# Remainders of weights written over the raw tiles in a transformer layer on eight cores

## The diff under test

The remainder is written over the raw tile it is made from, so the third ring goes. The front now has 4 raw slots and 3 rounded ones, the back 5 and 5, in the same memory. A load now waits until TensorE has used the unit that was in its slot. The points up to which ScalarE splits move with the slots. In GpSimd's `lo_of` the wait for a free slot goes.

```diff
-FRONT, BACK = (3, 2), (4, 3)
+FRONT, BACK = (4, 3), (5, 5)
+ON_POOL = 4
...
-    return kind == "down" or (kind, i) in (...) or U_BACK + BACK[1] + 1 <= u < U_FFN + BACK[1]
+    return kind == "down" or (kind, i) in (...) or U_BACK + ON_POOL <= u < U_FFN + 3
...
-        W_RAW, W_HI, W_LO = take(FRONT[0] * 1024), take(FRONT[1] * 1024), take(FRONT[1] * 1024)
+        W_RAW, W_HI = take(FRONT[0] * 1024), take(FRONT[1] * 1024)
...
-        B_HI, B_LO = B_RAW + BACK[0] * 1024, B_RAW + (BACK[0] + BACK[1]) * 1024
+        B_HI = B_RAW + BACK[0] * 1024
...
         def unit_lo(u, o=0, n=None):
-            back, _, s = ring(u)
-            return at_r((B_LO if back else W_LO) + s * 1024 + o, UNITS[u][2] if n is None else n)
+            back, r, _ = ring(u)
+            return at_r((B_RAW if back else W_RAW) + r * 1024 + o, UNITS[u][2] if n is None else n)
...
                 if u - first >= slots:
-                    sp.wait_ge(*lo_made(u - slots))
+                    sp.wait_ge(*weights_used(u - slots))
...
                 if (kind, i) in UNIT and job not in JOBS[:5]:
-                    split_to(min(UNIT[kind, i] + 2, U_BACK))
+                    split_to(min(UNIT[kind, i] + 3, U_BACK))
...
                 if st == 18:
-                    split_to(U_BACK + BACK[1])
+                    split_to(U_BACK + 3)
...
-            split_to(U_BACK + BACK[1] + 1)
+            split_to(U_BACK + 4)
...
-            split_to(U_FFN + BACK[1])
+            split_to(U_FFN + 4)
...
             for p in range(FK):
-                if p:
-                    split_to(UNIT["down", p - 1] + 1)
                 if p + 1 < FK:
                     split_to(UNIT["gu", 2 * p + 2] + 1)
...
                 copy(at_r(F_HI + p % 2 * OWN, OWN), at(GELU + p % 2 * OWN, OWN)).then_inc(S["f_hi"], 1)
+                split_to(UNIT["down", p] + 1)
...
             def lo_of(u):
 
                 pool.wait_ge(S["hi_split"], u + 1)
-                back, _, _ = ring(u)
-                slots = (BACK if back else FRONT)[1]
-                if u - (U_BACK if back else 0) >= slots:
-                    pool.wait_ge(*weights_used(u - slots))
                 tt(unit_lo(u), unit_raw(u), unit_hi(u).bitcast(F), ALU.subtract).then_inc(S["lo_pool"], 1)
```

More of the change, by code:

```diff
@@ L92 @@
 U_Z_END = UNIT["z", NX - 1] + 1
-FRONT, BACK = (3, 2), (4, 3)
+FRONT, BACK = (4, 3), (5, 5)
+ON_POOL = 4
 def ring(u):
-    (raws, splits), v = (FRONT, u) if u < U_BACK else (BACK, u - U_BACK)
-    return u >= U_BACK, v % raws, v % splits
+    (raws, his), v = (FRONT, u) if u < U_BACK else (BACK, u - U_BACK)
+    return u >= U_BACK, v % raws, v % his
 def lo_on_vector(u):
     kind, i, _ = UNITS[u]
-    return kind == "down" or (kind, i) in (("conv", 2), ("conv", X0 + 4), ("z", 2), ("z", 4), ("z", 6)) or U_BACK + BACK[1] + 1 <= u < U_FFN + BACK[1]
+    return kind == "down" or (kind, i) in (("conv", 2), ("conv", X0 + 4), ("z", 2), ("z", 4), ("z", 6)) or U_BACK + ON_POOL <= u < U_FFN + 3
 JOBS = [("conv", t, p) for p in range(3) for t in range(2)]
@@ L252, in encoder @@
         B_RAW = H_REGION + 24 * W
-        B_HI, B_LO = B_RAW + BACK[0] * 1024, B_RAW + (BACK[0] + BACK[1]) * 1024
-        assert B_LO + BACK[1] * 1024 <= H_REGION + 2 * KD * L
+        B_HI = B_RAW + BACK[0] * 1024
+        assert B_HI + BACK[1] * 1024 <= H_REGION + 2 * KD * L
         X1, OUTT, H2_HI, H2_LO = (X_REGION + i * KD * W for i in range(4))
@@ L1593, in _ @@
             mix_rest(11)
-            for u in range(U_BACK + BACK[1] + 1, U_FFN + BACK[1] - 1):
+            for u in range(U_BACK + ON_POOL, U_FFN + 2):
                 lo_of(u)
-                n = (u - U_BACK - BACK[1]) // 2
+                n = (u - U_BACK - ON_POOL + 1) // 2
                 if u % 2 == U_BACK % 2 and 1 <= n < NX - 1:
@@ L1645, in _ @@
                     added_squares()
-                    lo_of(U_FFN + BACK[1] - 1)
+                    lo_of(U_FFN + 2)
                     second_root()
@@ L1757, in _ @@
                     tt(at(SQS, W), at(SQS, W), at(SQS + W, W), ALU.add).then_inc(S["group_added"], 1)
-            for u in range(U_BACK, U_BACK + BACK[1] + 1):
+            for u in range(U_BACK, U_BACK + ON_POOL):
                 lo_of(u)
```

## The computation

```python
h = rms_norm(x, norm_mix_pre)
proj = h @ w_in                                  # 1024 x 4128: q, k, v, z, x/B/C, dt
attn = rms_norm(neighbourhood_attention(q, k, v, attn_rpb), attn_out_norm)
ssd = ssd_mixer(z, xbc, dt_raw, ...)             # conv, scan both ways, gate, norm
mix = jnp.concatenate([attn, ssd], axis=-1) @ w_out      # 1536 x 1024
x = x + rms_norm(mix, norm_mix_post)
h = rms_norm(x, norm_ffn_pre)
gate = depthwise_conv(h @ w_gate, ffn_conv_w, ffn_conv_b)
f = (jax.nn.gelu(gate, approximate=True) * (h @ w_up)) @ w_down   # 2816 wide
return x + rms_norm(f, norm_ffn_post)
```

## The kernel as it stood

| what | value |
|---|---|
| time, median of 3 runs (lowest, highest) | 700.36 us (690.27, 700.4) |
| profiled execution: time, span of its slowest core | 690.66 us, 688.9 us |
| spans of the 8 cores | 681.7 to 688.9 us |
| TensorE busy | 611.5 us (89%) |
| VectorE, ScalarE, GpSimd busy | 75%, 43%, 36% |
| TensorE busy, 140 to 210 us (input projection) | 70.00 of 70 us |
| TensorE busy, 440 to 475 us (output projection) | 30.17 of 35 us |
| TensorE busy, 500 to 600 us (feed-forward) | 97.88 of 100 us |
| DMA share in the same three stretches | 0.16, 0.62, 0.59 |
| chain that ended last | TensorE 47%, VectorE 32%, ScalarE 7%, DMA 4% |

### Profiler output for the unedited kernel

One profiled execution on the slowest core, in us unless ns is written; L12 is line 12 of the kernel. 1 busy time (PEld: TensorE's weight loads), 2 busy tenths in 40 slices (PEclk: granted clock), 3 DMA queues, 4 the chain that ended last, 5 costly groups with the idle time before them and its releaser, 6 DMA issues.

```text
span 688.9 us, 10324 instructions; the slowest of 8 cores (681.7 to 688.9 us)
## 1 busy us (share of the span) xinstructions
PE 611.5 (89%) x3996; PEld 546.3 (79%) x3996; DVE 513.3 (75%) x825; ACT 294.3 (43%) x519; POOL 250.5 (36%) x138
## 2 busy tenths in 40 slices
PE   1499899899997999998878986896889999999994
PEld 0289798799996999998854355896789999999993
DVE  1895965767867669669766666658888888888885
ACT  4533353433333343245345456455444444444433
POOL 2541412511421421413156233104255555555551
PEclk9999999999999999999999996898999999999998
DMA  8500112401113112112224223373345566655541
GB/s 230 178 31 1 61 62 78 119 31 52 62 52 76 37 52 71 43 52 93 91 85 126 74 71 115 98 211 98 122 156 181 178 178 173 184 181 181 183 153 61
DMA packets 29024, 73.75 MB, mean 107 GB/s; under 512 B 2544, under 2 KB 13616, under 8 KB 28976
## 3 DMA queue, kind: packets, MB, share of 16 engines
q1 hardware_dynamic: 25868, 70.96, 34.0%
q10 hardware_dynamic: 3108, 2.13, 1.1%
HBM read 72.00 MB, written 1.08 MB: 106 GB/s over the span
## 4 chain that ended last, share of the span: by engine, by line
PE 47%; DVE 32%; issue 7%; ACT 7%; DMA 4%; POOL 2%; SPq 1%; ACTq 0%; DVEq 0%; POOLq 0%
PE bank L501 11%; PE bank L503 11%; PE bank L502 11%; DVE working L1658 4%; DVE normalised_rounded L1268 4%; ACT normalised_rounded L937 3%; DVE working_rounded L1666 2%; DVE working L1293 2%; DMA weights<-w_proj 2%; DVE inputs L1280 2%; DVE working L1659 2%; PE bank L654 2%; DMA inputs<-x 1%; DVE working L1660 1%; PE bank L678 1%
## 5 line engine op out<-in xcount | busy, mean ns | idle before, releaser
L501 PE MATMUL bank<-normalised_rounded,weights_rounded 128*128 128x344 f32 (+4 forms) x480 | 158.8, 331 | 12.2 <-POOL weights_rounded L1697 5.1
L503 PE MATMUL bank<-normalised_rounded,weights_rounded 128*128 128x344 f32 (+4 forms) x480 | 154.9, 323 | 0.0
L502 PE MATMUL bank<-normalised_rounded,weights_rounded 128*128 128x344 f32 (+4 forms) x480 | 154.8, 323 | 0.0
L1697 POOL TENSOR_TENSOR normalised_rounded<-normalised,normalised_rounded 128x1024 fp32r<-128x1024 f32 (+1 forms) x45 | 106.7, 2374 | 108.5 <-ACT normalised_rounded L937 108.5
L1697 POOL TENSOR_TENSOR weights_rounded<-weights,weights_rounded 128x1024 fp32r<-128x1024 f32 x27 | 68.2, 2527 | 123.2 <-ACT weights_rounded L937 123.2
L501 PEld LDWEIGHTS bank<-normalised_rounded,weights_rounded 128*128 128x128 f32 x480 | 93.2, 194 | 17.4 <-issue 6.3
L501 PE MATMUL bank<-inputs_rounded,normalised_rounded 128*128 128x258 f32 (+1 forms) x336 | 97.2, 289 | 1.7 <-POOL normalised_rounded L1697 1.5
L937 ACT CAST normalised_rounded<-normalised 128x1024 fp32r<-128x1024 f32 (+1 forms) x82 | 81.8, 1003 | 38.9 <-PE bank L503 38.0
L502 PEld LDWEIGHTS bank<-normalised_rounded,weights_rounded 128*128 128x128 f32 x480 | 93.4, 194 | 2.8
L503 PEld LDWEIGHTS bank<-normalised_rounded,weights_rounded 128*128 128x128 f32 x480 | 93.1, 194 | 2.7
L503 PE MATMUL bank<-inputs_rounded,normalised_rounded 128*128 128x258 f32 (+1 forms) x336 | 94.5, 281 | 0.0
(11 more groups left out here) (232 smaller groups left out, 1200.8 us busy)
## 6 DMA issues: line engine op xcount, KB each, us to landing
normalised<-w_gu SPq DMA_DIRECT2D x44, 512.0 KB, 4.6
weights<-w_proj SPq DMA_DIRECT2D x32, 512.0 KB, 3.5
normalised<-w_down_rows SPq DMA_DIRECT2D x22, 512.0 KB, 3.5
normalised<-w_out_tiles SPq DMA_DIRECT2D x16, 384.0 KB, 4.1
inputs<-x SPq DMA_DIRECT2D x6, 688.0 KB, 12.4
working<-bias SPq DMA_DIRECT2D x16, 240.0 KB
working<-sums_by_head ACTq DMA_DIRECT2D x6, 346.7 KB
inputs<-x SPq DMA_DIRECT2D x1, 1032.0 KB, 6.1
```

The source lines that it names most:

```text
L501: mm(out, hi_w, hi, start=first, stop=False)
L502: mm(out, hi_w, lo, start=False, stop=False)
L503: return mm(out, lo_w, hi, start=False, stop=last)
L1697: tt(unit_lo(u), unit_raw(u), unit_hi(u).bitcast(F), ALU.subtract).then_inc(S["lo_pool"], 1)
```

## On the chip

Slower: a run takes 5.3% more time than it did.

The changed kernel took 728.15 us (median of 4 runs, 725.45 to 732.94), the kernel before 695.48 us beside it (690.27 to 700.4). The ratio is 1.0533 with a 95% interval of 1.0462 to 1.0604: the change makes the kernel 5% slower, and the forecast range ended at 702 us.

What follows compares the result with a forecast made beforehand. The prediction took TensorE to set the pace where the change acts. Its terms, -4 + 3.2 + 1.5 = +0.7 us on the profiled 690.66, gave about 691.4 us; the likeliest median was put at 692 us, range 685 to 702.

Steps and rivals of the forecast that it cites:

- The feed-forward stage has four units of lead and stays bound by TensorE.: Feed-forward stage: with weights four units ahead, TensorE would still set the pace; no time was added for this stage.
- its list: TensorE's waits for remainders: 5.1 us for GpSimd and 3.7 us for VectorE in first stages, 1.5 us in last ones.
- All that further split tiles can remove is 10.3 us; I credit 4.: TensorE's waits for remainders in the first and last stages: at most 10.3 us removable, 4 us counted as gain.
- The giving back: First stages: part of the removed wait is lost again, since the scan on VectorE behind ends no sooner; no separate size.
- The case for 680 us: Strongest faster case: earlier feed-forward splits move GpSimd's remainders out of VectorE's way, all listed waits vanish, nothing is given back.
- The read of the last output tile moves by 3.2 us.: Last output tile: ScalarE's read waits for a later load and its split, moving from 468.7 to about 471.9.
- 1.5 us more between the output tiles.: Between output tiles: load, split and VectorE's remainder just fill three units of slack, costing an estimated 1.5 us in all.
- the sum: Whole kernel: -4 + 3.2 + 1.5 = +0.7 us on the profiled 690.66 us.

## Looking back

### Why the prediction was wrong

The main cause: ScalarE splits the weights earlier, and so GpSimd's remainders run back to back beside VectorE, whose operations then stand still until GpSimd's end. In the feed-forward stage VectorE's remainder of the down unit takes 3.41 us for 1.21 us, the period of that stage goes from 8.75 to 9.32 us, and the stage from about 190.1 to 198.6 us on every core at full clock. With all else of the back half as changed, and only the splits of that stage held back until TensorE had used the unit three before, it took 187.6 us. With the whole change and the splits late in three places (the first units, between the output tiles, the feed-forward stage) the kernel took 695.75 us beside 693.28 of the kernel before, a ratio of 1.0105 (0.9968 to 1.0242) where the change had 1.0533.

The steps, one by one:

- **"The feed-forward stage has four units of lead and stays bound by TensorE."** This is the step that failed. The lead counts how early a weight is there; it says nothing of what splitting as early as possible does to the engine next door. TensorE had been busy for the whole of a period and was now busy for 0.95 of it, VectorE set the pace, the stage grew by 8.3 to 8.7 us on the cores at full clock, and TensorE waited 10.6 us there in twenty waits for VectorE's remainder of the down units. That wait was in the profile before, 1.5 us in two, and the prediction left it out of its list. An average hid the rest: VectorE was 75% busy, with its slack inside stalled operations.
- **"All that further split tiles can remove is 10.3 us; I credit 4."** Of the 10.3 us, 7.1 went: 5.1 to 1.1 us for GpSimd's remainders and 3.7 to 1.3 for VectorE's in the first stages, 1.5 to 0.8 in the last ones. But no 4 us were left of it. The giving back was expected in the scan behind these waits; it came at VectorE's chain for the step sizes, a row of short operations of 0.3 to 0.5 us each that TensorE waits for at about 84 us. Four remainders of GpSimd instead of two fell into that chain, TensorE's wait for it went from 1.8 to 6.1 us, and behind it TensorE worked at a granted clock of 0.50, its 1.2 GHz level, for about 8 us. The input projection took 315.5 to 324.5 us on the cores at full clock, where it had taken 312.6 to 319.0. With only the first splits put back, the wait was 1.8 us again and the kernel 7.3 us faster (710.71 for 718.0 us on the same chip).
- **The case for 680 us** had it that earlier splits in the feed-forward stage would move GpSimd's remainders out of VectorE's way. They moved two of them together, and the second onto a longer operation: the right place, with the sign turned round.
- **"The read of the last output tile moves by 3.2 us."** Right, mechanism and size: 3.1 us on the slowest core (3.6 us for 0.5 us behind the last product), where ScalarE stood before a split that waited for its load. In the kernel with the back half of the change alone, splits between the output tiles only as far ahead as before made the stretch from there to the second gate tile 24.3 to 24.8 us long instead of 26.1 to 27.8. The change as a whole lengthened that stretch by 4.0 to 5.6 us, since GpSimd's next remainder also came early and held one of VectorE's operations for 2.21 us instead of 0.47.
- **"1.5 us more between the output tiles."** About right: the output projection grew by 1.9 us on average, -0.4 to 3.6 from core to core.
- **The slowest core** had a term that the sum does not know: a stretch at a clock of 0.81 in the input projection. That stage took 338.7 us there and 316.5 us on a core without the stretch, and it is the largest single part of the slowest core's 36 us: 20.5 us. The change did not invent such stretches, since the kernel before has cores with mean clocks of 0.88 to 0.93 too. In six of the eight pairs of cores traced with one, the clock fell to 0.81 after TensorE had come out of a gap; one pair fell amid back-to-back products, and one was there almost from TensorE's first product on, ahead of the wait for the step sizes. What a stretch costs is set by who paces the stage: 13 us in the feed-forward stage where TensorE did, 2 us where VectorE did. On one chip they were in two of six runs of the change and none of eleven of the kernel before; on another, with the front half changed and its first splits late, in four of 12 runs and in seven of 17 of the kernel before. Whether the change makes them more frequent is not settled. On the first of these chips, where most runs had none, the change still cost 28 us (718.0 for 690.14).

On the stalls, the Trainium skill agrees: its page "GPSIMD Engine Reference", section "Specifications", says that GpSimd's ways into SBUF are shared with VectorE and collide with VectorE's instructions that have two SBUF inputs or run in a two-port mode. The rows fit it: VectorE's two remainders, of the activations (L1666) and of the down unit (L1268), have two SBUF inputs and were held, while L1657, which reads one of its inputs from a PSUM bank, took 0.41 us with GpSimd at work in the kernel with only the feed-forward splits late (it started at 597.97, beside a remainder from 597.91). L1658, a tensor_scalar with one SBUF input, was held too (2.04 us for 0.41); by the page it would have to run in a two-port mode, and no row shows its mode. The Trainium skill's page "SBUF — State Buffer", section "SBUF: two separate sides", calls the shared pair an exclusive lock for a whole instruction, and the rows agree: before, GpSimd's remainder ended at 568.39 and the held L1658 at 568.54.

### What to carry to other kernels

More slots for a producer do not only allow work to be done earlier: in an engine that goes as early as its waits allow, they make it so, and they pack its followers together. Before a ring is deepened, look at which operations of VectorE each GpSimd operation falls on, in the timeline of one period, and at what period VectorE would have if they fell elsewhere; an average busy share hides both. If the slots are wanted for memory or lead, the release of the work can be held where it was by the old wait, as in the kernel whose feed-forward stage took 187.6 us. That only undoes the loss: with the splits late in all three places the larger rings gained nothing (695.75 us beside 693.28).

### What the runs showed of the hardware

A remainder of 128x1024 on GpSimd takes 2.40 us, and VectorE operations of 0.31 to 0.49 us beside it took 2.0 to 2.5 us. Two such remainders without a pause held one VectorE operation behind the other and stretched a 1.21 us one to 3.41 us.

Behind a TensorE wait of 1.8 us the granted clock was 0.80 and 0.77 in two windows of 4 us; behind the wait of 6.1 us it was 0.50 in two such windows and 0.84 in the next. So a wait of 4.3 us more cost about 7 us.

The stretches at 0.81 came in pairs of neighbouring cores (0 and 1, 2 and 3, 4 and 5, 6 and 7), one or more pairs in a run, and on core 5 the clock was 0.76 to 0.81 in every window of 20 us from 140 to 300 us.
